# Pick matrices written at full width and turned in one pass, with neighbouring expert-weight rows on each partition in the first two routed layers

## What was changed

Each pick is written twice side by side (128 columns), so that one matmul gives both halves of the rows. The turn uses an fp32r unit matrix and no longer a float32 one; this matrix is loaded and cast at the start. In the weight loads, partition p takes neighbouring rows of DRAM (`(p k)` in place of `(k p)`), and x, gate, up and h are read with matching strides. The tile of h moves to the memory of the second half of `pair_gate_up`, with one wait more.

```diff
-    def __init__(self, tag, wg, wu, wd, layer):
+    def __init__(self, tag, wg, wu, wd, wd_rows, layer):
         self.tag, self.wg, self.wu, self.wd, self.layer = tag, wg, wu, wd, layer
+        self.wd_rows = wd_rows
...
     B.dn = [sb(f"dn_raw{s}", [P, 2, D]) for s in range(RING)]
     B.x = sb("x", [P, NT, D])
     NCON = 4 * P + 40 + HALF
-    B.con = sb("con", [P, NCON])
+    B.con = sb("con", [P, NCON - P])
+    B.unit = sb("unit", [P, P], F32R)
     B.small = sb("small", [P, 176])
     B.posm = sb("posm", [P, NT, 24])
     B.comb = sb("comb", [P, NT, 24])
...
     B.gut = sb("pair_gate_up", [P, 2, 512], offset=at_sg)
     B.hs = sb("pair_hT", [P, 4, 2, HALF], F32R, offset=at_sg + 4096)
-    B.hp = sb("pair_h", [P, 4, HALF], offset=at_hT)
-    B.Pp = sb("pair_pick", [P, 2, NT, HALF], F32R, offset=at_pick)
+    B.hp = sb("pair_h", [P, 4, HALF], offset=at_sg + 2048)
+    B.Pp = sb("pair_pick", [P, 2, (at_hT - at_pick) // 4], F32R, offset=at_pick)
     B.PT2 = [sb("pair_pickT0", [P, 2, NT, P], F32R, offset=at_pick + 1024),
              sb("pair_pickT1", [P, 2, NT, P], F32R, offset=at_hT + 1024)]
     arena = at[0]
...
-    ident = B.con[:, 0:P]
+    unit = B.unit[:]
+    ident = unit.bitcast(F32)
+    unit_in = sb("unit_in", [P, P], offset=at_xs)
...
                     sp.wait_ge(*low(ph, e - 2, 2, 2 * half + 1))
                 elif p.prev_dn[q] is not None:
                     wait(sp, *p.prev_dn[q])
-                sp.dma_start(B.dn[q][:], ph.wd[ph.layer, e][:, 2 * half:2 * half + 2, :]).then_inc(s.dn_in[q], 16)
+                sp.dma_start(B.dn[q][:], ph.wd_rows[ph.layer, e][:, 2 * half:2 * half + 2, :]).then_inc(s.dn_in[q], 16)
         for e in range(ph.experts + 1):
             if e < ph.experts:
...
                     pe.wait_ge(sem(made_), NT * ph.r + t + 1)
                 for dc in range(4):
                     k = 4 * half + dc
-                    mm = pe.matmul(PS[:, half, dc * P:(dc + 1) * P], part[:, t, k * P:(k + 1) * P], B.Pp[:, :, t, :],
+                    mm = pe.matmul(PS[:, half, dc * P:(dc + 1) * P], part[:, t, k * P:(k + 1) * P], B.Pp[:, :, t * P:t * P + HALF],
                                    start=(dc == 0 and t == 0 and part is B.xhi), stop=False, skip_group_check=True)
         mm.then_inc(s.gathered, 1)
+
+    def twice(a_, t):
+
+        return B.Pp[:, a_, t * P:(t + 1) * P]
     def pe_pair_pickT(pe, ph, bank):
         for a_ in range(2):
             for t in range(NT):
                 c = (a_ * NT + t) * P
-                for r0 in (0, HALF):
-                    mm = pe.matmul(PS[r0:r0 + HALF, bank, c:c + P], B.Pp[:, a_, t, :].bitcast(F32), ident,
-                                   start=True, stop=True, skip_group_check=True)
+                mm = pe.matmul(PS[:, bank, c:c + P], twice(a_, t), unit, start=True, stop=True,
+                               skip_group_check=True)
         mm.then_inc(s.pickT, 1)
     def pe_pair_weights(pe, ph, j, bank):
         for a_ in range(2):
             for t in range(NT):
-                for r0 in (0, HALF):
-                    mm = pe.matmul(PS[r0:r0 + HALF, bank, a_:a_ + 1], B.Pp[:, a_, t, :].bitcast(F32),
-                                   B.comb[:, t, 2 * j + a_:2 * j + a_ + 1], start=(t == 0), stop=(t == NT - 1),
-                                   skip_group_check=True)
+                mm = pe.matmul(PS[:, bank, a_:a_ + 1], twice(a_, t).bitcast(F32),
+                               B.comb[:, t, 2 * j + a_:2 * j + a_ + 1], start=(t == 0), stop=(t == NT - 1),
+                               skip_group_check=True)
         mm.then_inc(s.pickT, 1)
     def pe_pair_scatter(pe, ph, e):
...
         act.wait_ge(*used(ph, e, part, 3))
         wait(act, s.t_done, 2 * (ph.experts * ph.r + e))
-        nc.scalar.copy(B.gut[:, part, :], PS[:, part, :]).then_inc(s.gut_out, 1)
+        if part:
+            wait(act, s.ht_lo, 2 * (ph.experts * ph.r + e))
+        nc.scalar.copy(B.gut[:, part, :].rearrange("p (c f) -> p c f", c=4),
+                       PS[:, part, :].rearrange("p (f c) -> p c f", c=4)).then_inc(s.gut_out, 1)
     def act_pair_silu(act, ph, e):
...
         wait(dve, s.pickT, 2 * (ph.experts // 2 * ph.r + j))
         for a_ in range(2):
             for t in range(NT):
-                ins = nc.vector.tensor_scalar(B.Pp[:, a_, t, :], iota[:, 0:HALF],
+                ins = nc.vector.tensor_scalar(twice(a_, t).rearrange("p (h c) -> p h c", h=2),
+                                              iota[:, 0:HALF].unsqueeze(1).to_broadcast([P, 2, HALF]),
                                               B.posm[:, t, 2 * j + a_:2 * j + a_ + 1], None, EQ)
         ins.then_inc(s.pick, 2)
...
         pe.matmul(PS[:, ph.lg_bank + 1, 2 * E:3 * E], ones, M[:, 0, :], start=True, stop=False)
         pe.matmul(PS[:, ph.lg_bank + 1, 2 * E:3 * E], ones, M[:, 1, :], start=False, stop=True).then_inc(sem("counted"), 1)
+    def dealt(ph, x, t, source=False):
+
+        if not isinstance(ph, Packed):
+            return x[:, t, :]
+        return x[:, t, :].rearrange("p (c k) -> p k c" if source else "p (k c) -> p k c", k=KD)
+
     def act_x_half(act, ph, t):
         act.wait_ge(sem("x_done"), NT * ph.ln - NT + t + 1)
-        nc.scalar.copy(B.xhi[:, t, :], B.x[:, t, :]).then_inc(sem("x_hi"), 1)
+        nc.scalar.copy(dealt(ph, B.xhi, t), dealt(ph, B.x, t, True)).then_inc(sem("x_hi"), 1)
     def dve_x_half(dve, ph, t):
         dve.wait_ge(sem("x_hi"), NT * ph.r + t + 1)
-        nc.vector.tensor_tensor(B.xlo[:, t, :], B.x[:, t, :], B.xhi[:, t, :].bitcast(F32),
-                                SUB).then_inc(sem("x_lo"), 1)
+        nc.vector.tensor_tensor(dealt(ph, B.xlo, t), dealt(ph, B.x, t, True),
+                                dealt(ph, B.xhi, t).bitcast(F32), SUB).then_inc(sem("x_lo"), 1)
     def act_router(act, ph):
         E = ph.experts
...
     def pe_idle_work(pe, bank, count):
         for _ in range(count):
-            pe.matmul(PS[:, bank, :], ident, B.con[:, 0:512], start=True, stop=True)
+            pe.matmul(PS[:, bank, 0:480], ident, B.con[:, 0:480], start=True, stop=True)
     def pe_before_turn(pe, ph):
...
     with nc.Block() as block:
         @block.sync
         def _(sp):
-            sp.dma_start(B.con[:], a["con"]).then_inc(s.con_in, 16)
+            sp.dma_start(unit_in[:], a["con"][:, 0:P]).then_inc(sem("unit_in"), 16)
+            sp.dma_start(B.con[:], a["con"][:, P:NCON]).then_inc(s.con_in, 16)
             sp.dma_start(built[0][4][:], memory).then_inc(sem("mem_inM0"), 16)
             for ph, b in zip(phases, built):
                 if isinstance(ph, Packed):
...
         @block.tensor
         def _(pe):
+            pe.wait_ge(sem("unit"), 1)
             pe.wait_ge(s.con_in, 16)
             for n, (ph, b) in enumerate(zip(phases, built)):
                 if isinstance(ph, Packed):
...
         @block.scalar
         def _(act):
+            act.wait_ge(sem("unit_in"), 16)
+            nc.scalar.copy(unit, unit_in[:]).then_inc(sem("unit"), 1)
             for n, (ph, b) in enumerate(zip(phases, built)):
                 if isinstance(ph, Packed):
                     act_packed_phase(act, ph)
...
               range(2, 7) if i == 0 else (0, 1, 2, 3, 6, 7), r=state["m"], own=1 - i)
         state["m"] += 1
         if f"E{i}" in which:
-            ph = Packed(f"E{i}", routed(a["w_gate"]), routed(a["w_up"]), routed(a["w_down"]), i)
+            rows = lambda w_: w_.rearrange("l e (p k) f -> l e p k f", p=P)
+            ph = Packed(f"E{i}", rows(a["w_gate"]), rows(a["w_up"]), routed(a["w_down"]), rows(a["w_down"]), i)
             ph.ln, ph.r, ph.own_moments = len(phases), state["r"], 0
             ph.gb = (a["ln2_g"][i:i + 1, :], a["ln2_b"][i:i + 1, :])
             ph.g0 = state["g"]
```

More of the change, by code:

```diff
@@ L217, in program @@
     PS = nc.alloc_psum_tensor("ps", [P, 8, 512], F32)
-    ident = B.con[:, 0:P]
[L219 to L225, removed]
+    unit = B.unit[:]
+    ident = unit.bitcast(F32)
+    unit_in = sb("unit_in", [P, P], offset=at_xs)
+    before = B.con[:, 0:P]
+    ones = B.con[:, P:2 * P]
+    iota = B.con[:, 2 * P:3 * P]
+    first16 = B.con[:, 3 * P:3 * P + 16]
+    index16 = B.con[:, 3 * P + 16:3 * P + 32]
+    rank = B.con[:, 3 * P + 32:3 * P + 40]
+    fold = B.con[:, 3 * P + 40:3 * P + 40 + HALF]
     def wait(eng, s, v):
```

## The program it belongs to

```python
def grouped_moe(x, router_w, router_b, w_gate, w_up, w_down):
    ...                                   # combine: (tokens, 16), two entries per token not zero
    out = jnp.zeros_like(xt)
    for e in range(N_EXPERTS):
        h = jax.nn.silu(xt @ w_gate[e]) * (xt @ w_up[e])     # (1024, 512) weights
        out = out + combine[:, e:e + 1] * (h @ w_down[e])    # (512, 1024) weights
    return out.reshape(bsz, seq, d)
```

## Baseline

| | before |
|---|---|
| median of the runs | 2360.31 us |
| profiled execution, its own time | 2356.7 us |
| its span in the trace | 2354.3 us |
| mean granted TensorE clock | 0.963 |
| busy, TensorE / VectorE / ScalarE | 94% / 77% / 63% |
| 300 to 360 us (first routed layer), TensorE / VectorE / ScalarE busy | 59.15 / 56.75 / 51.40 of 60 us |
| 300 to 360 us, granted clock, DMA | 1.00, 352 GB/s |
| 720 to 780 us (second routed layer), TensorE / VectorE / ScalarE busy | 59.03 / 55.52 / 49.52 of 60 us |
| 720 to 780 us, granted clock, DMA | 1.00, 352 GB/s |

### Its profile

The page is one execution under the profiler, slowest core; times in us unless marked ns, Lnnn a source line. Parts: engine busy times, 40 slices in busy tenths (PEclk is TensorE's granted clock), DMA queues, the critical chain, the costliest instruction groups (busy, mean ns, idle before and its releaser), DMA issues. The chain is left out here.

```text
span 2354.3 us, 29279 instructions
## 1 busy us (share of the span) xinstructions
PE 2210.3 (94%) x11084; PEld 1804.7 (77%) x11084; DVE 1819.5 (77%) x2179; ACT 1489.7 (63%) x1879; POOL 34.7 (1%) x53
## 2 busy tenths in 40 slices
PE   8889999899899997998999798999999999999996
PEld 6767888696678886866887567888888888888885
DVE  2578999655889997756553667888898888989897
ACT  3438888532488885533443454777787777877774
POOL 0000000000000000000000000000000000000000
PEclk9979999899799999999999898999999999999999
DMA  8269999544599986515661208998998989989892
GB/s 289 76 243 354 357 354 349 186 131 151 213 364 349 352 319 187 157 37 197 220 216 67 58 1 329 333 393 324 336 380 322 394 324 346 370 328 388 323 360 90
DMA packets 315296, 621.87 MB, mean 264 GB/s; under 512 B 13436, under 2 KB 108380, under 8 KB 315152
## 3 DMA queue, kind: packets, MB, share of 16 engines
q1 hardware_dynamic: 310848, 608.43, 72.3%
q0 software_dynamic: 3872, 11.28, 1.6%
q10 hardware_dynamic: 432, 0.23, 0.1%
HBM read 618.84 MB, written 1.06 MB: 263 GB/s over the span
## 5 line engine op out<-in xcount | busy, mean ns | idle before, releaser
L952 DVE TENSOR_TENSOR block_lo<-gu_raw,block_hi 128x1024 fp32r<-128x1024 f32 x396 | 468.7, 1221 | 56.6 <-ACT block_hi L864 49.7
L864 ACT CAST block_hi<-gu_raw 128x1024 fp32r<-128x1024 f32 x396 | 410.1, 1051 | 73.0 <-PE ps L759 39.1
L759 PE MATMUL ps<-block_hi,xe_hi 128*128 128x512 f32 x792 | 314.2, 397 | 0.6 <-DVE xe_lo L977 0.6
L759 PE MATMUL ps<-block_hi,xe_lo 128*128 128x512 f32 x792 | 309.7, 391 | 0.0
L759 PE MATMUL ps<-block_lo,xe_hi 128*128 128x512 f32 x792 | 309.2, 390 | 0.0
L1341 DVE TENSOR_TENSOR block_lo<-gu_raw,block_hi 128x1024 fp32r<-128x1024 f32 x256 | 298.6, 1219 | 9.2 <-ACT block_hi L1229 7.5
L952 DVE TENSOR_TENSOR block_lo<-dn_raw,block_hi 128x1024 fp32r<-128x1024 f32 x198 | 235.3, 1223 | 38.9 <-ACT block_hi L864 35.2
L1229 ACT CAST block_hi<-gu_raw 128x1024 fp32r<-128x1024 f32 x256 | 252.3, 1049 | 10.6 <-PE ps L1090 9.5
L864 ACT CAST block_hi<-dn_raw 128x1024 fp32r<-128x1024 f32 x198 | 203.8, 1049 | 39.3 <-PE ps L759 36.5
L1090 PE MATMUL ps<-block_hi,pair_x 128*128 128x512 f32 x512 | 205.5, 401 | 0.0
L1090 PE MATMUL ps<-block_lo,pair_x 128*128 128x512 f32 x512 | 202.2, 395 | 0.0
(11 more groups left out here) (447 smaller groups left out, 3956.3 us busy)
## 6 DMA issues: line engine op xcount, KB each, us to landing
gu_raw<-moe_w_gate SPq DMA_DIRECT2D x99, 1024.0 KB, 8.4
gu_raw<-moe_w_up SPq DMA_DIRECT2D x99, 1024.0 KB, 8.4
dn_raw<-moe_w_down SPq DMA_DIRECT2D x99, 1024.0 KB, 9.2
gu_raw<-w_gate SPq DMA_DIRECT2D x64, 1024.0 KB, 7.5
gu_raw<-w_up SPq DMA_DIRECT2D x64, 1024.0 KB, 7.5
dn_raw<-w_down SPq DMA_DIRECT2D x64, 1024.0 KB, 7.5
gu_raw<-even_w_in SPq DMA_DIRECT2D x12, 1024.0 KB, 11.0
gu_raw<-ffn_w_gate SPq DMA_DIRECT2D x11, 1024.0 KB, 5.5
```

Of the source, the lines that this page charges most:

```text
L759: mm = pe.matmul(PS[:, part, :], (B.xehi, B.xelo)[pa][e % 2][:, k, :], (B.whi, B.wlo)[pw][:, b, (k % 2) * 512:(k % 2 + 1) * 512], start=(k ...
L864: nc.scalar.copy(B.whi[:, wide_buffer(ph, block), :], src).then_inc(s.dn_hi if block[2] == 2 else s.gu_hi, 1)
L952: nc.vector.tensor_tensor(B.wlo[:, b, :], wide_raw(ph, *block)[0], B.whi[:, b, :].bitcast(F32), SUB).then_inc(s.dn_lo if block[2] == 2 els ...
```

## Timing with the edit

The edit cost 0.64% of the run time.

The changed kernel takes 2373.68 us (median of six runs, 2369.91 to 2378.82) against 2359.09 us for the kernel before (six runs, 2354.97 to 2363.27). The ratio is 1.0064, with a 95% interval of 1.0048 to 1.0079: slower by 14.6 us, outside the predicted range. The profiled execution has a span of 2370.7 us against 2354.3 us, 16.4 us more.

A forecast was written before the change was run, and what follows sets the result against it. The prediction took VectorE's order to set the pace in the steady routed layers. Its terms, +3 +0.4 +1 -2, gave about +2 us and a forecast of 2362 us, with 2350 to 2369 as the range.

The forecast's parts named there:

- VectorE sets the pace in the steady part: Steady routed layers: VectorE waits only for ScalarE casts that its own multiplication of h released, 5.9 + 4.1 us over 160 us.
- TensorE's gain becomes a longer wait for y_lo: Steady routed layers: nearly all of the 17 us TensorE gets back over 16 pairs was expected to become waiting.
- the wider picks: VectorE's path: four picks per pair at 128 columns, 0.12 to 0.25 us per pair, counted as +3 us in the sum.
- Longer rows of the weight loads shorten nothing: Steady routed layers: no weight load ends an engine's wait; loads land in about 7.5 us in a two-expert ring.
- TensorE is relieved by 1.05 us a pair, 0.77 from the turn and 0.28 from the weights: Each pair of experts: 16 instructions become 4 and 16 become 8, at equal cost of each; 17 us over 16 pairs.
- The relief is worth 2 us, in the first experts: First experts of each layer, where TensorE still holds ScalarE up: a gain of 2 us in all.
- The strided reads of x cost 0.5 us a layer: Reads of x in each layer: may cost 0.5 us per layer, counted as +1 us in the sum.
- The added load delays the first products by 0.4 us: Kernel start: the additional load delays the memory's load by about 0.4 us, counted as +0.4 us.
- The other way out: Steady part: TensorE, 99% busy, is the true pace; some 12 of 17 us kept, 2349 us; faster by over 0.2%: chance 0.22.

## Afterwards

### Why the prediction was wrong: the slack that it called harmless let the clock fall

**The main cause.** The kernel got slower by 14.6 us (2359.09 to 2373.68), and about half of that is the price of slack on TensorE. The change relieves TensorE in a loop whose pace VectorE sets. Once per pair of experts TensorE then stands idle longer ahead of the turn of gate and up (waits for y_lo, VectorE's split of the expert's output, of up to 1.5 us in the steady steps, 0.5 us before). Behind some of these waits its granted clock fell from 2.4 to 1.2 GHz, and the products there started 0.42 us apart in place of 0.23. With every turn of the picks done three times over, which is work without use, and nothing else changed, the ratio to the kernel before went from 1.0064 (1.0048 to 1.0079) to 1.0034 (1.0021 to 1.0047): about 7 of the 15 us came back, with 2 to 12 as an estimate of the bounds from the two intervals. The rest goes to fixed costs: wider picks (2.6 us), the new layout with the load at the start (3.9 us) and, by estimate, dearer weights products (1.6 us).

The table has the longest waits and the falls of one profile for each kernel, and the mean over all runs of the time at 1.2 GHz, worked out as 2 x (1 - mean granted clock) x span. "Layout alone" has TensorE's products and the 64-column picks as before, with the new layout and the load at the start; the four rows that begin with "changed," are the changed kernel with one thing altered.

| kernel | longest wait for y_lo, 240 to 400 us | falls in the steady steps, both layers, and waits over 1 us there | mean us at 1.2 GHz, all runs | ratio to before |
|---|---|---|---|---|
| before | 0.5 | 0, 0 | 177 to 181 | 1 |
| layout alone | 0.5 | 0, 0 | 190 | 1.0023 |
| changed, useless work in the slack | 0.4 | 0, 0 | 185 | 1.0034 |
| changed, TensorE's part put back | 0.7 | 0, 0 | 190 | 1.0036 |
| changed, weights products put back | 1.4 | 3, 6 | 200 | 1.0047 |
| changed, layout put back | 1.3 | 2, 8 | 204 | 1.0059 |
| changed | 1.3 | 3, 5 | 210 | 1.0064 |

Against the kernel before run beside them, the three altered kernels without falls in the steady steps have 8 to 9 us more at 1.2 GHz (190, 190 and 185 against 181, 181 and 177), and the two with falls 23 us more (204 against 181, 200 against 177). In the steady steps of all seven profiles, none of 45 waits of at most 0.95 us had a fall behind it, and 8 of 19 waits of 1.14 to 1.69 us had one. So a longer wait made a fall possible but did not settle it: in the changed kernel the wait of 1.24 us at 270 us led to 0.52 granted, and one of 1.24 us at 814 us to none (1.00 from 817.1 to 820.4 us).

The Trainium skill (TensorE: Matmul & The Clock Gate, in its Part 1) says that the half rate is the default state and activity of the array lifts it. The trace agrees in so far as no fall in the steady steps came without idle time of over 1 us ahead of it: 0.52 granted from 273.5 to 276.8 us behind a wait of 1.24 us, and 1.00 before it.

Point by point:

- *VectorE sets the pace in the steady part; TensorE's gain becomes a longer wait for y_lo.* Right. The wait went from 1.7 to 3.5 us in 160 us, and no pair of experts got shorter. A pair grew by 0.13 us, where 0.12 to 0.25 had been forecast for the wider picks (249 to 282 ns each).
- *Longer rows of the weight loads shorten nothing.* Right as far as seen: 57,000 packets fewer, the same landing times, no wait that they end.
- *TensorE is relieved by 1.05 us a pair, 0.77 from the turn and 0.28 from the weights.* Mis-sized. The turn of the picks gave 0.64 us (1.03 to 0.39), and the weights products, halved in number, cost 0.24 us more (0.57 to 0.81). The relief was 0.40 us. Equal cost of each instruction was assumed from the count alone, though the stationary tile had doubled from 64 to 128 columns.
- *The relief is worth 2 us, in the first experts; elsewhere it changes nothing.* This is the step that failed: in place of a gain of 2 us came a loss of about 7 us by the slack. In the first pair of a layer, where TensorE is behind at half clock, the weights products grew instead, from 1.02 to 1.87 us, as the two timelines show:

```profile
159.59 1.02 PE L1153 MATMUL ps<-comb,pair_pick 128*64 128x1 f32 x16 [2.02 <-DVE pair_x L1375]
...
160.54 0.79 PE L1090 MATMUL ps<-block_hi,pair_x 128*128 128x512 f32 x1
```

```profile
160.39 1.87 PE L1159 MATMUL ps<-comb,pair_pick 128*128 128x1 f32 x8 [3.92 <-DVE pair_x L1385]
...
162.11 0.77 PE L1094 MATMUL ps<-block_hi,pair_x 128*128 128x512 f32 x1
```

  And elsewhere the slack was not free: each fall of the clock in the steady steps cost 18.96 - 18.09 = 0.87 us, and the useless work brought about 7 us back.
- *The strided reads of x cost 0.5 us a layer.* Too small, and no row had stood behind it. x_lo went from 1222 to 2045 ns on VectorE and x_hi from 1045 to 2032 ns on ScalarE. In the first layer VectorE begins the router's work 0.45 us earlier than before (139.36 against 139.81 us) and reaches the split of the gathered rows 0.79 us later (159.04 against 158.25 us): 1.24 us lost on the path, 0.14 of it by the wider picks. With the new layout and the load of the unit matrix alone the kernel took 3.9 us more than before.
- *The added load delays the first products by 0.4 us.* Right: they start at 7.18 against 6.75 us.
- *The other way out: TensorE is the true pace, and some 12 us of its relief are kept.* It did not come: no pair of experts got shorter. Its 2349 us lay below the range of 2350 to 2369 that was stated.

**What the sum is now.** About 7 us for the slack (from the useless work), 2.6 us for the wider picks, 3.9 us for the layout with the load at the start: 13.5 of 14.6 us. The dearer weights products at the two layers' starts, an estimate of 2 x 0.8 = 1.6 us, would make it 15.1. The terms come from medians of runs that scatter by 8 to 12 us, and the layout taken out of the changed kernel saved only 1.7 us, so the fit may be in part luck.

**What stays open.** Of the 16.4 us between the two profiled executions, the falls inside the steady steps make up only 3 x 0.87 = 2.6 us, while the last three steps of the two layers make up 8.8. There TensorE waits up to 2.7 us for y_lo in both kernels, and there too the wait alone does not settle whether the clock falls: before, a wait of 1.93 us passed without a fall; after, one of 1.69 us had one, and the turn of gate and up behind it took 3.14 us in place of 1.97.

```profile
892.68 1.97 PE L1105 MATMUL ps<-con,pair_gate_up 128*128 128x64 f32 x16 [1.93 <-DVE y_lo L1367]
```

```profile
904.58 3.14 PE L1109 MATMUL ps<-con,pair_gate_up 128*128 128x64 f32 x16 [1.69 <-DVE y_lo L1377]
```

Over the seven profiles these steps took from 83.6 us (useless work in the slack) through 85.0 (before) to 92.5 (the layout alone) and 93.8 us (the changed kernel). The useless work did not shorten the waits there (1.9 and 2.67 us, as in the changed kernel), yet 10.2 us of the difference between the two profiles lie in these steps and only 2.5 in the steady ones; and with TensorE's old work the layout alone has the falls too. So the 7 us are shown as what filling the slack gives back over all runs, but the stretch in which most of them lie is not. With one profile for each kernel it can't be said how much of the last steps the change makes and how much is where a fall happens to land. Filling the waits of these last steps was not tried.

### What to carry to other kernels

Ask of every microsecond taken from TensorE whether TensorE is what the loop waits for. If another engine sets the pace, the gain is only a longer idle stretch, and that can be worse than nothing when the granted clock falls behind it, as here by about 7 of 2359 us; compare the longest waits and the granted clock window by window, before and after. Price a product by its stationary columns and its passes from a row of the same shape, not by the count of instructions, and price a strided read from a trace before it goes on the path.

### What the runs showed of the hardware

- A wait of TensorE of 1.24 us, followed by 1.8 us of narrow float32 products, was followed by half the granted clock at one place (0.52 from 273.5 to 276.8 us) and not at another (815 us). Over the steady steps of seven profiles, 8 of 19 waits of 1.14 to 1.69 us had a fall behind them, and none of 45 waits of at most 0.95 us. Small changes of the mean granted clock tell: over 70 runs of the seven kernels, 0.001 of it goes with about 2.3 us of span (a straight line through clock and span of each run).
- A read of float32 with a stride of eight elements (32 bytes) in SBUF took VectorE 2045 ns in place of 1222 and ScalarE 2032 in place of 1045 for 128x1024. ScalarE's copy of 128x512 out of PSUM with a stride of four elements took 582 ns in the mean, as without a stride. The Trainium skill (SBUF — State Buffer, Door 1: The DMA port swizzle, in its note on cachelines) says that an access which crosses to another line of 16 bytes pays, so that float32 strides of up to four elements are free; the SBUF rows agree for a stride of eight, and no read compared here has a stride of four in SBUF.
- Float32 products with one moving column: 8 of them (16 instructions) with 64 stationary columns, alternating between the two halves of the output rows, took 0.57 us in all; 4 (8 instructions) with 128 stationary columns took 0.81 us. The fp32r turn of the picks took 4 instructions for 4 products, the float32 turn 16 for 8.
